# Products between different chunks of the gated recurrence through chunk states

## The chip, the cores and the metric

The kernel runs on one core of one Trainium2 chip. The metric is device time in microseconds (us); the figure for the kernel before is the median of 3 runs.

## The reference

One decoder layer: an RMSNorm, one combined projection, two mixers side by side (a gated linear recurrence and a sparse attention with an indexer that selects 128 keys per query), an output projection, then a SwiGLU feed-forward. There are 512 tokens of width 1024. The change touches only the gated recurrence, which has 4 heads with keys and values of width 128:

```python
def step(state, chunk):
    qb, kb, vb, gb = chunk
    b = jnp.cumsum(gb, axis=2)
    diff = b[:, :, :, None, :] - b[:, :, None, :, :]
    decay = jnp.exp(jnp.where(causal, diff, -jnp.inf))
    scores = jnp.einsum('bhtk,bhtsk,bhsk->bhts', qb, decay, kb)
    o = (jnp.einsum('bhts,bhsv->bhtv', scores, vb)
         + jnp.einsum('bhtk,bhkv->bhtv', qb * jnp.exp(b), state))
    b_last = b[:, :, -1:, :]
    new_state = (jnp.exp(b_last[:, :, 0, :])[..., None] * state
                 + jnp.einsum('bhsk,bhsv->bhkv', kb * jnp.exp(b_last - b), vb))
    return new_state, o
```

## The kernel before

**Staging.** Everything is written out by hand: five instruction streams (TensorE `pe`, VectorE `dve`, ScalarE `act`, GpSimd `pool`, SyncE `sp`) that meet only at semaphores. Each engine runs its own stream in order. The projection is cut into 33 groups, numbered `g` = 0 to 32, two to a chunk of weights. A group on TensorE is `project(g)`: 24 matmuls of 512 columns, three for each of 8 slices of the contraction (line 1157). Weights arrive as float32 in two `raw` buffers; ScalarE writes a rounded copy (`w_hi`, line 554), VectorE the remainder (`w_lo`, line 798).

**What hangs on the groups.** The other work of the mixers is attached to group numbers. On TensorE, after `project(g)`, comes the piece of the recurrence that belongs to `g`; VectorE and ScalarE have pieces between their evacuations of the groups. Seven levels of the recurrence (groups 14 to 20, `level`, line 1231) build the scores inside a chunk of 128 tokens, `Sd`. They leave `A`, the queries decayed from their chunk's start, and `kT`, the keys decayed to their chunk's end, both with the key width over the partitions. `eB` has the decay over each whole chunk.

**Between chunks.** Four chunks of 128 tokens have 6 pairs of different chunks (`PAIRS`). VectorE scales two operands (`chunk_ends`, lines 895 and 897) at group 21. TensorE makes the scores of each pair and head after group 22 (`between_chunks`, line 1255), ScalarE copies them to `So` (line 700), and after group 23 TensorE multiplies all scores with the values `V` (`recurrence_out`, line 1268). VectorE copies the result to `ya` (line 1069). ScalarE squares it at group 25 for the norm, scales it at 26 and 27, and TensorE turns it after group 29 (`turn_y`, line 1276).

**Other names.** `V`'s odd chunks lie in mirrored row order and come through two trips to HBM (lines 500 and 502). `silu_mul` (line 854) finishes a group of the gate on VectorE after ScalarE's sigmoid (line 619). `topk_round` (lines 860 and 861) is one of 48 rounds of the key selection on VectorE, spread over the groups by `topk_share`. GpSimd fetches bias tiles over `qT` and `kT` (line 507) once TensorE has read these. Attention starts at the last two groups.

Of the kernel before, what the change touches and what calls it, by code (L numbers as in the profile page):

```python
# [7 lines left out]
P = 128  # L8
# [3 lines left out]
ALU = mybir.AluOpType  # L12
ACT = mybir.ActivationFunctionType

HEADS_A, DK = 4, 128
# [19 lines left out]
def hymba_layer(nc, x, w_in, lb_logits, hgrn_gnorm, rel_bias, w_o, norm_pre_mix, norm_post_mix,  # L35
# [3 lines left out]
    TB = S // P  # L39
    KT = D // P  # L40
    FT = F // P
    W = HEADS_A * DK
# [35 lines left out]
    LEVELS = [1, 2, 4, 8, 16, 32, 64]  # L78

    G_L0 = first_group["i"] + 1  # L80
    LEVEL_AT = {G_L0 + l: l for l in range(len(LEVELS))}
    G_DIAG = G_L0 - 1
    G_ENDS, G_OFF, G_REC, G_YNORM, G_YTURN, G_YGATE = (G_L0 + len(LEVELS) + n for n in (0, 1, 2, 4, 8, 9))
    PAIRS = [(c, s) for c in range(TB) for s in range(c)]
    AHEAD = 3
    G_TOPK = first_group["f"] + 2
    UNITS = TB * HEADS_B
# [10 lines left out]
    with ExitStack() as ctx:  # L98
# [3 lines left out]
        def sem(name):  # L102
            return ctx.enter_context(nc.semaphore(name))
# [40 lines left out]
        def a1(o, n):  # L144
            return A1[:, o:o + n]
# [7 lines left out]
        V = a1(6144, 2048)  # L153
# [1 line left out]
        A = a1(19456, 2048)  # L155
        Vn = a1(21504, 1024).rearrange("p (m n) -> p m n", m=2)
        Sd = a1(12288, 2048).rearrange("p (c n) -> p c n", c=TB)
        So = a1(14336, 3072).rearrange("p (i n) -> p i n", i=len(PAIRS))
        UX, LX = a1(17408, 512), a1(17920, 512)
        xin = a1(18432, 4096).rearrange("p (t d) -> p t d", t=TB)  # L160
        rl = [a1(18432, 512), a1(18944, 512), a1(3072, 512)]
        DOT_BANK = (4, 5, 7)
# [73 lines left out]
        s_T = sem("block_decay")  # L236
        s_adv = sem("level_reached")
        s_Z = sem("level_operands")
        s_end = sem("chunk_ends_ready")
        s_lvl = sem("level_scores_psum")  # L240
        s_ma = sem("level_merged")
        s_vs = sem("odd_v_rows_stored")
        s_vm = sem("odd_v_rows_mirrored")
        s_vr = sem("odd_v_rows_landed")
        s_off = sem("offdiag_psum")
        s_ofs = sem("offdiag_sbuf")
        s_o = sem("hgrn_o_psum")
        s_half = sem("half_of_squares")
        s_ya = sem("hgrn_o_sbuf")
# [31 lines left out]
        def hb(t, h):  # L281
            return t[:, h * S:(h + 1) * S]
# [159 lines left out]
        def _(pool):  # L442
# [59 lines left out]
            pool.dma_start(V.rearrange("p (m e n) -> p m e n", e=2, n=W)[:, :, 1, :],  # L502
                           vmir.rearrange("m p n -> p m n")).then_inc(s_vr, 16)
            pool.wait_ge(s_gst, 16)
            pool.wait_ge(s_off, len(PAIRS))
            for h in range(HEADS_B):
                pool.dma_start(Bh[:, h, S - NEAR:S], bass.AP(tensor=gscr.tensor, offset=h * P * (NEAR + P) + P - 1,
                                                             ap=[[NEAR + P - 1, P], [1, NEAR]])).then_inc(s_bh, 16)
# [41 lines left out]
        def _(act):  # L550
# [120 lines left out]
            for g, (j, kind, c, m) in enumerate(groups):  # L671
                for u in indexer_beside(g):
                    n = (u // 8 + 2) * P
                    act.wait_ge(s_dot, u + 1)
                    if u >= 3:
                        act.wait_ge(s_sc, u - 2)
                    act.activation(rl[u % 3][:, 0:n], PS[:, DOT_BANK[u % 3], 0:n], ACT.Relu).then_inc(s_rl, 1)
                if j + 2 == AHEAD and last_of_chunk(g):
                    split(j + 2)
                if g == len(groups) - 2:  # L680
                    for i in range(3):
                        attend(i)
                    evac(g)
                    attend(3)
                elif g == len(groups) - 1:
                    for i in range(4, 8):
                        attend(i)
                    evac(g, (0,))
                    attend(8)
                    evac(g, (1,))  # L690
                else:
                    evac(g)
                if last_of_chunk(g) and j + 2 <= J_WO and j + 2 != AHEAD:
                    split(j + 2)
                if g + 1 in LEVEL_AT:
                    level_operands(LEVEL_AT[g + 1])
                if g == G_OFF:
                    for i in range(len(PAIRS)):
                        act.wait_ge(s_off, i + 1)
                        act.activation(So[:, i, :], PS[:, 4 + i % 4, :], ACT.Copy).then_inc(s_ofs, 1)  # L700
                if g in (G_YNORM + 1, G_YNORM + 2):
                    act.wait_ge(s_rs, norm("hgrn", 0))
                    for i in range(8 * (g - G_YNORM - 1), 8 * (g - G_YNORM)):
                        o = act.activation(ya[:, i * DK:(i + 1) * DK], ya[:, i * DK:(i + 1) * DK], ACT.Copy,
                                           scale=rstd[:, 16 + i:17 + i])
                    o.then_inc(s_yn, 1)
                if g == G_YNORM:
                    act.wait_ge(s_ya, TB)
                    for i in range(16):
                        if i == 8:  # L710
                            o.then_inc(s_half, 1)
                            act.wait_ge(s_half, 1)
                        o = act.activation(junk[:, i % 8 * DK:(i % 8 + 1) * DK], ya[:, i * DK:(i + 1) * DK],
                                           ACT.Square, accum_out=ss[:, 16 + i:17 + i])
                    o.then_inc(s_ss, 1)
# [71 lines left out]
        def _(dve):  # L787
# [78 lines left out]
            rounds = iter(range(48))  # L866

            def topk_share(g):
                if g < G_L0 - 1 or G_OFF <= g <= G_YNORM:
                    return (1, 2) if last_of_chunk(g) else (2, 1)  # L870
                return (1, 0) if g < G_L0 + 3 else (1, 1)

# [14 lines left out]
                        o = dve.copy_predicated(v, m, s)  # L887
                    o.then_inc(s_ma, 1)

            def chunk_ends():  # L890
                advance(len(LEVELS))
                dve.wait_ge(s_adv, len(LEVELS) + 1)
                dve.wait_ge(s_T, len(LEVELS))
                for h in range(HEADS_A):
                    dve.tensor_scalar(UX[:, h * P:(h + 1) * P], hb(A, h)[:, 3 * P:4 * P], eB[:, h, 2:3], None,
                                      ALU.mult)
                    o = dve.tensor_scalar(LX[:, h * P:(h + 1) * P], hb(kT, h)[:, 0:P], eB[:, h, 1:2], None,
                                          ALU.mult)
                o.then_inc(s_end, 1)

            def diagonal():
                dve.wait_ge(s_const, 3)
# [108 lines left out]
            for g, (j, kind, _, m) in enumerate(groups):  # L1011
# [4 lines left out]
                if g + 1 in LEVEL_AT:  # L1016
                    advance(LEVEL_AT[g + 1])
                if g == G_ENDS:
                    chunk_ends()
                if g == G_YGATE:  # L1020
                    y_gate()
                for u in indexer_beside(g):
# [34 lines left out]
                if g == first_group["q"] - 1:  # L1057
                    for h in range(HEADS_A):
                        evacuated(dve, first_group["f"] + h)
                        o = dve.tensor_scalar(hb(bT, h), hb(kT, h), lbw[:, 5, h:h + 1], lbw[:, 4, h:h + 1],  # L1060
                                              ALU.mult, ALU.add)
                    link(o)
                    for e in range(2):
                        o = dve.tensor_scalar(chunks_of(kT, e), in_row_order(bT, e), -1.0, 1.0, ALU.mult, ALU.add)
                    o.then_inc(s_f, 1)
                if g == G_REC:
                    for c in range(TB):
                        dve.wait_ge(s_o, c + 1)
                        dve.tensor_copy(ya[:, c * W:(c + 1) * W], PS[:, 4 + c, :]).then_inc(s_ya, 1)
# [84 lines left out]
        def _(pe):  # L1154
# [87 lines left out]
                                      hb(qT, h)[:, c * P:(c + 1) * P], start=True, stop=True)  # L1242
                    o.then_inc(s_lvl, 1)

            def between_chunks():
                pe.wait_ge(s_end, 1)
                for i, (c, s) in enumerate(PAIRS):
                    if i < 4:
                        pe.wait_ge(s_ma, TB + 2 * len(LEVELS) - (1, 0, 3, 2)[i])
                    else:  # L1250
                        pe.wait_ge(s_ofs, i - 3)
                    for h in range(HEADS_A):
                        q = UX[:, h * P:(h + 1) * P] if c == 3 and s < 2 else hb(A, h)[:, c * P:(c + 1) * P]
                        k = LX[:, h * P:(h + 1) * P] if c > 1 and s == 0 else hb(kT, h)[:, s * P:(s + 1) * P]
                        o = pe.matmul(PS[:, 4 + i % 4, h * P:(h + 1) * P], k, q, start=True, stop=True)  # L1255
                    o.then_inc(s_off, 1)

            def recurrence_out():
                pe.wait_ge(s_ofs, len(PAIRS))
                pe.wait_ge(s_ma, 2 * len(LEVELS) + TB)  # L1260
                for g in range(4):
                    evacuated(pe, first_group["i"] + g)
                pe.wait_ge(s_vr, 16)
                for c in range(TB):
                    for h in range(HEADS_A):
                        for s in range(c + 1):
                            S_t = Sd[:, c, :] if s == c else So[:, PAIRS.index((c, s)), :]
                            o = pe.matmul(PS[:, 4 + c, h * P:(h + 1) * P], S_t[:, h * P:(h + 1) * P],  # L1268
                                          V[:, s * W + h * DK:s * W + (h + 1) * DK], start=(s == 0), stop=(s == c))
                    o.then_inc(s_o, 1)  # L1270

            def turn_y():
# [114 lines left out]
            for g in range(2, len(groups)):  # L1387
                project(g)
                if g in LEVEL_AT:
                    level(LEVEL_AT[g])  # L1390
                elif g == G_DIAG:
                    diagonals()
                elif g == G_OFF:
                    between_chunks()
                elif g == G_REC:
                    recurrence_out()
                elif g == G_YTURN:
                    turn_y()
# [131 lines left out]
```

## Time and profile before

| | |
|---|---|
| median of 3 runs (lowest to highest) | 691.6 us (691.22 to 691.63) |
| span of the profiled execution, first to last instruction | 689.9 us |
| TensorE busy | 681.3 us (99%) |
| VectorE busy | 378.2 us (55%) |
| ScalarE busy | 263.5 us (38%) |
| GpSimd busy | 90.7 us (13%) |
| granted TensorE clock, mean | 0.998 |

The profiled execution has no time of its own beside its span. The median of the runs is 1.7 us above that span; this is the start and the end that the span leaves out, together with what differs from run to run. TensorE's rows overlap, since matmuls are pipelined: a row lasts longer than the distance from its start to the next row's start. Costs on TensorE are therefore read from the distances.

### The profile page before, as it was taken

Reading aid. Unit: us, or ns where it says so; the run is one execution under the profiler, and the core shown is the slowest. Engines: PE = TensorE matmul, PEld = TensorE weight load, DVE = VectorE, ACT = ScalarE, POOL = GpSimd, SP = SyncE. Lnnn points to the kernel's source line nnn. Section 1 sums busy time; section 2 is a strip of 40 time slices with the busy share of each in tenths; the row PEclk is TensorE's granted clock in tenths of the full one; section 3 lists DMA queues with packets and bytes.
Section 4 is the critical chain, followed back from the end, with each engine's and each line's share of the span. In section 5 each row is a group of like instructions: output and inputs, shape, how many; then the busy total and the mean of one; then the engine's idle time right before and its main releaser. Section 6 shows DMA issues by size and latency. Waiting matters only on the chain.

```text
span 689.9 us, 8564 instructions
## 1 busy us (share of the span) xinstructions
PE 681.3 (99%) x3465; PEld 576.9 (84%) x3465; DVE 378.2 (55%) x553; ACT 263.5 (38%) x413; POOL 90.7 (13%) x129
## 2 busy tenths in 40 slices
PE   8999999999999999999999999999999999999996
PEld 6878888888988889888988888888888888888885
DVE  6766999998678677348443434344333441212215
ACT  6656324544068676336331322313232131221212
POOL 4700400000416385002000000000000000000000
PEclk9999999999999999999999999999999999999999
DMA  8453133332522303150431233231323313233103
GB/s 265 129 175 97 26 100 116 105 113 62 184 62 63 120 2 123 65 180 0 154 122 62 66 117 103 80 123 61 123 85 98 123 61 123 70 114 116 68 0 122
DMA packets 49368, 68.59 MB, mean 99 GB/s; under 512 B 5041, under 2 KB 39857, under 8 KB 49330
## 3 DMA queue, kind: packets, MB, share of 16 engines
q1 hardware_dynamic: 45760, 60.16, 27.2%
q0 software_dynamic: 3280, 7.35, 3.0%
q8 instruction: 27, 0.44, 0.3%
q10 hardware_dynamic: 290, 0.55, 0.2%
q14 instruction: 11, 0.09, 0.0%
HBM read 65.40 MB, written 4.74 MB: 102 GB/s over the span
## 4 chain that ended last, share of the span: by engine, by line
PE 94%; DVE 2%; ACT 1%; issue 1%; DMA 1%; POOL 0%; DVEq 0%; POOLq 0%; SPq 0%
PE PS L1157 81%; PE PS L1369 2%; PE PS L1231 2%; PE PS L1268 1%; PE PS L1207 1%; PE PS L1206 1%; PE PS L1380 1%; PE PS L1303 1%; PE PS L1201 1%; PE PS L1255 1%; DMA A<-in_x_dram 1%; PE PS L1241 1%; ACT A L730 0%; DVE A L1089 0%; DVE A L1095 0%
## 5 line engine op out<-in xcount | busy, mean ns | idle before, releaser
L798 DVE TENSOR_TENSOR w_lo<-raw,w_hi 128x2048 fp32r<-128x2048 f32 x50 | 114.6, 2292 | 181.3 <-ACT w_hi L554 181.1
L1157 PE MATMUL PS<-hT_lo,w_hi 128*128 128x512 f32 (+2 forms) x568 | 213.9, 377 | 0.0
L1157 PE MATMUL PS<-hT_hi,w_lo 128*128 128x512 f32 (+2 forms) x568 | 212.7, 374 | 0.0
L1157 PE MATMUL PS<-hT_hi,w_hi 128*128 128x512 f32 (+2 forms) x568 | 212.7, 374 | 0.0
L554 ACT ACTIVATE w_hi<-raw 128x2048 fp32r<-128x2048 f32 x50 | 95.7, 1914 | 213.0 <-PE PS L1157 212.3
L1157 PEld LDWEIGHTS PS<-hT_hi,w_hi 128*128 128x128 f32 (+1 forms) x568 | 106.6, 188 | 19.7
L1157 PEld LDWEIGHTS PS<-hT_lo,w_hi 128*128 128x128 f32 (+1 forms) x568 | 106.7, 188 | 18.7 <-issue 0.2
L1157 PEld LDWEIGHTS PS<-hT_hi,w_lo 128*128 128x128 f32 (+1 forms) x568 | 106.6, 188 | 18.2
L1157 PE MATMUL PS<-w_hi,ff 128*128 128x512 f32 x352 | 108.4, 389 | 0.0
L1157 PEld LDWEIGHTS PS<-w_hi,ff 128*128 128x128 f32 x352 | 66.1, 188 | 13.8
L1157 PE MATMUL PS<-w_lo,ff 128*128 128x512 f32 x176 | 68.5, 389 | 0.0
L451 POOL TENSOR_TENSOR rstd<-ms,mhalf 128x1 f32<-128x1 f32 x16 | 10.2, 635 | 415.5 <-ACT ms L733 404.4
L1157 PE MATMUL PS<-w_lo,hT_hi 128*128 128x512 f32 x112 | 44.6, 398 | 0.0
L1157 PE MATMUL PS<-w_hi,hT_hi 128*128 128x512 f32 x112 | 43.7, 390 | 0.0
L1157 PE MATMUL PS<-w_hi,hT_lo 128*128 128x512 f32 x112 | 43.6, 389 | 0.0
L1118 DVE TENSOR_TENSOR A<-PS,A 128x512 f32<-128x512 f32 x22 | 15.2, 692 | 47.6 <-issue 27.6
L1157 PEld LDWEIGHTS PS<-w_lo,ff 128*128 128x128 f32 x176 | 33.0, 188 | 6.7
L860 DVE MAX8 top<-A 128x8 f32<-128x256 f32 (+2 forms) x48 | 26.7, 557 | 0.7
L934 DVE SCALAR_TENSOR_TENSOR QK<-PS,QK 64x512 fp32r<-64x512 f32 x33 | 22.7, 688 | 6.2 <-ACT QK L605 4.0
L861 DVE MATCH_REPLACE8 A<-top,A 128x256 f32<-128x256 f32 (+2 forms) x48 | 26.0, 542 | 0.0
L534 POOL TENSOR_TENSOR A<-A 128x256 f32<-128x256 f32 (+2 forms) x24 | 24.5, 1044 | 5.9 <-DVE nm L999 5.3
L1157 PEld LDWEIGHTS PS<-w_hi,hT_hi 128*128 128x128 f32 x112 | 21.0, 188 | 4.4
(179 smaller groups left out, 764.4 us busy)
## 6 DMA issues: line engine op xcount, KB each, us to landing
raw<-in_w_in_dram SPq DMA_DIRECT2D x15, 1024.0 KB, 5.8
raw<-in_w_gate_dram SPq DMA_DIRECT2D x11, 1024.0 KB, 5.3
raw<-in_w_up_dram SPq DMA_DIRECT2D x11, 1024.0 KB, 5.3
raw<-in_w_down_dram SPq DMA_DIRECT2D x11, 1024.0 KB, 4.9
raw<-in_w_o_dram SPq DMA_DIRECT2D x4, 1024.0 KB, 4.9
A<-in_x_dram SPq DMA_DIRECT2D x4, 512.0 KB, 6.4
A<-in_x_dram POOLq DMA_DIRECT2D x4, 512.0 KB, 5.4
out_dram<-A SPq DMA_DIRECT2D x8, 256.0 KB, 2.0
```

What stands on the lines that cost most here:

```text
L451: pool.tensor_tensor(rstd[:, col:col + 1], ms[:, col:col + 1], mhalf[:, 0:1], ALU.pow).then_inc(s_rs, 1)
L534: pool.tensor_tensor(BM[u % 3][:, 0:n], M, Bh[:, h, (TB - 1 - b) * P:S], ALU.subtract).then_inc(s_bm, 1)
L554: act.activation(w_split(j)[0], raw_view(j), ACT.Copy).then_inc(s_hi, 1)
L798: dve.tensor_tensor(lo, raw_view(j), hi.bitcast(F32), ALU.subtract).then_inc(s_lo, 1)
L860: link(dve.max(top8[:, :], SC[b]))
L861: link(dve.match_replace(SC[b], top8[:, :], SC[b], TAKEN))
L934: o = dve.scalar_tensor_tensor(out=t, in0=p, scalar=scale, in1=hi, op0=ALU.mult, op1=ALU.subtract)
L1118: dve.tensor_tensor(fraw[f % 2], PS[:, 2 + f % 2, :], sig[f % 2], ALU.mult).then_inc(s_fr, 1)
L1157: o = pe.matmul(out, lhs[a], rhs[b], start=(first and n == 0), stop=(last and n == 2))
L1201: o = pe.transpose(PS[:, bank + k // 4, (k % 4) * P:(k % 4 + 1) * P], src[:, k * P:(k + 1) * P], ident[:, :])
L1231: o = pe.matmul(PS[:, level_bank(l, p), h * P:(h + 1) * P], a, late(l)[:, m * P:(m + 1) * P], start=True, stop=True)
L1369: o = pe.matmul(PS[:, 4 + b % 2, h * DH:(h + 1) * DH], PT[u % 2][:, s * P:(s + 1) * P], av[:, s * W + h * DH:s * W + (h + 1) * DH], start= ...
```

## The change

The scores between different chunks go. In their place the keys `kT` of chunks 0 to 2 are turned (12 transposes after group 22), each chunk's turned keys are multiplied with its values (12 matmuls after group 23), and the three chunk states `St` are summed: the first is a copy on ScalarE, the second and third are `eB` times the state before plus the new product, on VectorE. `recurrence_out` moves from group 23 to group 24, and has for each chunk and head one product `Sd` by `V` and, from the second chunk on, one product `A` by the state. `G_YNORM` and all later numbers stay.

```diff
-    G_ENDS, G_OFF, G_REC, G_YNORM, G_YTURN, G_YGATE = (G_L0 + len(LEVELS) + n for n in (0, 1, 2, 4, 8, 9))
+    G_ENDS, G_KEYS, G_STATE, G_REC, G_YNORM, G_YTURN, G_YGATE = (G_L0 + len(LEVELS) + n for n in (0, 1, 2, 3, 4, 8, 9))
...
-            pool.wait_ge(s_off, len(PAIRS))
+            pool.wait_ge(s_kt, TB - 1)
...
-                if g == G_OFF:
-                    for i in range(len(PAIRS)):
-                        act.wait_ge(s_off, i + 1)
-                        act.activation(So[:, i, :], PS[:, 4 + i % 4, :], ACT.Copy).then_inc(s_ofs, 1)
+                if g == G_KEYS:
+                    for c in range(TB - 1):
+                        act.wait_ge(s_kt, c + 1)
+                        act.activation(Kn[:, c, :], PS[:, 4 + c, :], ACT.Copy).then_inc(s_kts, 1)
+                if g == G_STATE:
+                    act.wait_ge(s_kv, 1)
+                    act.activation(St[:, 0, :], PS[:, 4, :], ACT.Copy).then_inc(s_st0, 1)
...
-            def chunk_ends():
-                advance(len(LEVELS))
-                dve.wait_ge(s_adv, len(LEVELS) + 1)
+            def later_states():
                 dve.wait_ge(s_T, len(LEVELS))
-                for h in range(HEADS_A):
-                    dve.tensor_scalar(UX[:, h * P:(h + 1) * P], hb(A, h)[:, 3 * P:4 * P], eB[:, h, 2:3], None,
-                                      ALU.mult)
-                    o = dve.tensor_scalar(LX[:, h * P:(h + 1) * P], hb(kT, h)[:, 0:P], eB[:, h, 1:2], None,
-                                          ALU.mult)
-                o.then_inc(s_end, 1)
+                dve.wait_ge(s_st0, 1)
+                for c in range(1, TB - 1):
+                    dve.wait_ge(s_kv, c + 1)
+                    for h in range(HEADS_A):
+                        own = slice(h * P, (h + 1) * P)
+                        o = dve.scalar_tensor_tensor(out=St[:, c, own], in0=St[:, c - 1, own], scalar=eB[:, h, c:c + 1],
+                                                     in1=PS[:, 4 + c, own], op0=ALU.mult, op1=ALU.add)
+                    o.then_inc(s_st, 1)
+                    dve.wait_ge(s_st, c)
...
-            def between_chunks():
-                pe.wait_ge(s_end, 1)
-                for i, (c, s) in enumerate(PAIRS):
-                    if i < 4:
-                        pe.wait_ge(s_ma, TB + 2 * len(LEVELS) - (1, 0, 3, 2)[i])
-                    else:
-                        pe.wait_ge(s_ofs, i - 3)
+            def turn_keys():
+                pe.wait_ge(s_adv, len(LEVELS) + 1)
+                for c in range(TB - 1):
+                    pe.wait_ge(s_ma, TB + 2 * len(LEVELS) - (1, 0, 3)[c])
                     for h in range(HEADS_A):
-                        q = UX[:, h * P:(h + 1) * P] if c == 3 and s < 2 else hb(A, h)[:, c * P:(c + 1) * P]
-                        k = LX[:, h * P:(h + 1) * P] if c > 1 and s == 0 else hb(kT, h)[:, s * P:(s + 1) * P]
-                        o = pe.matmul(PS[:, 4 + i % 4, h * P:(h + 1) * P], k, q, start=True, stop=True)
-                    o.then_inc(s_off, 1)
+                        o = pe.transpose(PS[:, 4 + c, h * P:(h + 1) * P], hb(kT, h)[:, c * P:(c + 1) * P], ident[:, :])
+                    o.then_inc(s_kt, 1)
...
+            def chunk_states():
                 for g in range(4):
                     evacuated(pe, first_group["i"] + g)
                 pe.wait_ge(s_vr, 16)
+                pe.wait_ge(s_kts, TB - 1)
+                for c in range(TB - 1):
+                    for h in range(HEADS_A):
+                        o = pe.matmul(PS[:, 4 + c, h * P:(h + 1) * P], Kn[:, c, h * P:(h + 1) * P],
+                                      V[:, c * W + h * DK:c * W + (h + 1) * DK], start=True, stop=True)
+                    o.then_inc(s_kv, 1)
+
+            def recurrence_out():
+                pe.wait_ge(s_ma, 2 * len(LEVELS) + TB)
                 for c in range(TB):
+                    if c == 0:
+                        pe.wait_ge(s_st0, 1)
+                    else:
+                        pe.wait_ge(s_st, min(c, TB - 2))
                     for h in range(HEADS_A):
-                        for s in range(c + 1):
-                            S_t = Sd[:, c, :] if s == c else So[:, PAIRS.index((c, s)), :]
-                            o = pe.matmul(PS[:, 4 + c, h * P:(h + 1) * P], S_t[:, h * P:(h + 1) * P],
-                                          V[:, s * W + h * DK:s * W + (h + 1) * DK], start=(s == 0), stop=(s == c))
+                        o = pe.matmul(PS[:, 4 + c, h * P:(h + 1) * P], Sd[:, c, h * P:(h + 1) * P],
+                                      V[:, c * W + h * DK:c * W + (h + 1) * DK], start=True, stop=(c == 0))
+                        if c:
+                            o = pe.matmul(PS[:, 4 + c, h * P:(h + 1) * P], hb(A, h)[:, c * P:(c + 1) * P],
+                                          St[:, c - 1, h * P:(h + 1) * P], start=False, stop=True)
                     o.then_inc(s_o, 1)
```

On TensorE, between groups 22 and 23 and between 23 and 24, the kernel before has these rows (a row with x39 stands for 39 equal instructions; the words in brackets are the semaphores that the instruction waits for):

```order
L1255 MATMUL PS<-A 128x128 [waits level_merged,chunk_ends_ready]
L1255 MATMUL PS<-A 128x128 x3
...
L1255 MATMUL PS<-A 128x128 [waits offdiag_sbuf]
L1255 MATMUL PS<-A 128x128 x3
L1157 MATMUL PS<-hT_lo,w_hi 128x512 [waits proj_evacuated3,w_lo_ready]
...
L1268 MATMUL PS<-A 128x128 [waits proj_evacuated3,proj_evacuated2,proj_evacuated0,proj_evacuated1,odd_v_rows_landed,level_merged,offdiag_sbuf]
L1268 MATMUL PS<-A 128x128 x39
L1157 MATMUL PS<-hT_lo,w_hi 128x512 [waits proj_evacuated0,w_lo_ready]
```

The changed kernel has three places, after groups 22, 23 and 24 (its line 1257 is the transpose, 1267 keys by values, 1279 and 1282 the output, 1164 the projection):

```order
L1257 MATMUL PS<-ident,A 128x128 [waits level_merged,level_reached]
L1257 MATMUL PS<-ident,A 128x128 x3
...
L1267 MATMUL PS<-A 128x128 [waits proj_evacuated0,odd_v_rows_landed,proj_evacuated3,keys_turned_sbuf,proj_evacuated2,proj_evacuated1]
L1267 MATMUL PS<-A 128x128 x11
L1164 MATMUL PS<-hT_lo,w_hi 128x512 [waits proj_evacuated0,w_lo_ready]
...
L1279 MATMUL PS<-A 128x128 [waits first_state,level_merged]
L1279 MATMUL PS<-A 128x128 x3
L1279 MATMUL PS<-A 128x128 [waits later_states]
L1282 MATMUL PS<-A 128x128
```

The 24 and 40 matmuls in two places became 12 transposes, 12 matmuls and 28 matmuls in three; the wait for the values moved with the second piece, and the third piece waits for states from ScalarE and VectorE.

On VectorE, from the last step of the levels at group 21 to the evacuation of group 25, the kernel before has (854 is the gate's multiplication, 860 and 861 a round of the selection, 798 a weight split, 934 the evacuation of group 25):

```order
L967 TENSOR_TENSOR A<-A 128x8x64 x2
L895 TENSOR_SCALAR A<-A,eB 128x128 [waits block_decay,level_reached]
L897 TENSOR_SCALAR A<-A,eB 128x128
...
L854 TENSOR_TENSOR A<-PS,A 128x512 [waits silu_sigmoid_ready,dve_chain]
...
L1069 COPY A<-PS 128x512 [waits hgrn_o_psum,dve_chain]
L1069 COPY A<-PS 128x512 [waits hgrn_o_psum] x3
L860 MAX top<-A 128x8
...
L934 SCALAR_TENSOR_TENSOR QK<-PS,QK 64x512 [waits stack_hi_ready,dve_chain]
```

In the changed kernel the same stretch has (858 gate, 864 and 865 selection, 901 the states, 1076 the copy of the output, 802 the weight split, 939 the evacuation of group 25):

```order
L972 TENSOR_TENSOR A<-A 128x8x64 x2
L858 TENSOR_TENSOR A<-PS,A 128x512 [waits silu_sigmoid_ready]
...
L901 SCALAR_TENSOR_TENSOR A<-A,eB,PS 128x128 [waits first_state,chunk_key_value_psum,block_decay,dve_chain]
L901 SCALAR_TENSOR_TENSOR A<-A,eB,PS 128x128 x3
L901 SCALAR_TENSOR_TENSOR A<-A,eB,PS 128x128 [waits chunk_key_value_psum,later_states]
L901 SCALAR_TENSOR_TENSOR A<-A,eB,PS 128x128 x3
L864 MAX top<-A 128x8 [waits later_states]
L865 MATCH_REPLACE A<-top,A 128x512 [waits dve_chain]
...
L1076 COPY A<-PS 128x512 [waits hgrn_o_psum,dve_chain]
L1076 COPY A<-PS 128x512 [waits hgrn_o_psum] x3
L802 TENSOR_TENSOR w_lo<-raw,w_hi 128x2048 [waits w_hi_ready]
```

Eight scalings left group 21, eight state instructions came in at group 23 after two rounds of the selection, and the copy of the output moved to group 24, ahead of that group's weight split. The number of selection rounds at each group is the same.

## Rows read from the trace of the kernel before

**Rows 1.** The page: span, TensorE's busy time, its granted clock in 40 slices

```profile
span 689.9 us, 8564 instructions
...
PE 681.3 (99%) x3465; PEld 576.9 (84%) x3465; DVE 378.2 (55%) x553; ACT 263.5 (38%) x413; POOL 90.7 (13%) x129
...
PEclk9999999999999999999999999999999999999999
```

**Rows 2.** The waits of TensorE, longest and shortest: us, times, longest

```profile
PE PS L1283 <- POOL ident L458: 1.6, 1, 1.6
...
PE PS L1369 <- DVE A L323: 0.2, 1, 0.2
```

**Rows 3.** The chain that ended last: start us, us, what

```profile
155.61 10.90 PE PS L1157 x48
166.50 5.36 PE PS L1255 x48
171.86 5.46 PE PS L1157 x24
177.31 8.93 PE PS L1268 x80
186.25 32.66 PE PS L1157 x144
218.91 1.75 PE PS L1276 x16
```

**Rows 4.** Line 1276, the transposes: ns min/median/max, first and last start

```profile
L1276 PE MATMUL PS<-ident,A x16: 270/272/273, 218.7 to 220.4; 128*128 128x128 f32 x16
```

**Rows 5.** Busy time by stretch, around line 1276: the granted clock is third from the end

```profile
218.00:222.00 4.00, 4.00 (x27) 3.54 (x27) 2.72 (x3) 3.77 (x5) 2.32 (x3) 1.00 0.00 0
```

**Rows 6.** Timeline of VectorE: start us, us, instruction, idle time before it and its end

```profile
164.09 0.28 DVE L895 TENSOR_SCALAR A<-A,eB 128x128 f32<-128x128 f32 x1
...
165.66 0.68 DVE L854 TENSOR_TENSOR A<-PS,A 128x512 f32<-128x512 f32 x1
...
169.03 0.68 DVE L854 TENSOR_TENSOR A<-PS,A 128x512 f32<-128x512 f32 x1
...
171.14 2.29 DVE L798 TENSOR_TENSOR w_lo<-raw,w_hi 128x2048 fp32r<-128x2048 f32 x1
...
175.67 0.68 DVE L861 MATCH_REPLACE8 A<-top,A 128x512 f32<-128x512 f32 x1
178.05 0.69 DVE L854 TENSOR_TENSOR A<-PS,A 128x512 f32<-128x512 f32 x1 [1.71 <-ACT A L619]
...
181.68 1.89 DVE L1069 COPY A<-PS 128x512 f32<-128x512 f32 x3
186.28 0.69 DVE L1069 COPY A<-PS 128x512 f32<-128x512 f32 x1 [2.71 <-PE PS L1268]
...
192.44 0.69 DVE L854 TENSOR_TENSOR A<-PS,A 128x512 f32<-128x512 f32 x1 [4.08 <-ACT A L619]
...
194.55 2.29 DVE L798 TENSOR_TENSOR w_lo<-raw,w_hi 128x2048 fp32r<-128x2048 f32 x1
...
199.79 1.39 DVE L934 SCALAR_TENSOR_TENSOR QK<-PS,QK 64x512 fp32r<-64x512 f32 x2
```

**Rows 7.** Line 916 on VectorE: ns min/median/max, first and last start

```profile
L916 DVE SCALAR_TENSOR_TENSOR A<-PS,gn,A x4: 742/742/751, 224.4 to 226.4; 128x512 f32<-128x512 f32 x4
```

**Rows 8.** Timeline of ScalarE at groups 22 and 23

```profile
166.54 0.60 ACT L619 ACTIVATE A<-PS 128x512 f32<-128x512 f32 x1 [4.84 <-PE PS L1157]
167.03 1.90 ACT L554 ACTIVATE w_hi<-raw 128x2048 fp32r<-128x2048 f32 x1
168.83 2.77 ACT L700 ACTIVATE A<-PS 128x512 f32<-128x512 f32 x5
```

**Rows 9.** Timeline of GpSimd: the load of the mirrored values

```profile
145.35 0.77 POOL L502 DMA_DIRECT2D A<-odd_v_rows_mirror  x1 [14.67 <-DMA odd_v_rows_mirror<-odd_v_rows]
```

**Rows 10.** DMA issues: KB each, us from issue to landing

```profile
A<-odd_v_rows_mirror POOLq DMA_DIRECT2D x1, 512.0 KB, 6.1
```

More of the change, by code:

```diff
@@ L82, in hymba_layer @@
     G_DIAG = G_L0 - 1
-    G_ENDS, G_OFF, G_REC, G_YNORM, G_YTURN, G_YGATE = (G_L0 + len(LEVELS) + n for n in (0, 1, 2, 4, 8, 9))
-    PAIRS = [(c, s) for c in range(TB) for s in range(c)]
+    G_ENDS, G_KEYS, G_STATE, G_REC, G_YNORM, G_YTURN, G_YGATE = (G_L0 + len(LEVELS) + n for n in (0, 1, 2, 3, 4, 8, 9))
     AHEAD = 3
@@ L157, in hymba_layer @@
         Sd = a1(12288, 2048).rearrange("p (c n) -> p c n", c=TB)
-        So = a1(14336, 3072).rearrange("p (i n) -> p i n", i=len(PAIRS))
-        UX, LX = a1(17408, 512), a1(17920, 512)
+        Kn = a1(14336, 1536).rearrange("p (c n) -> p c n", c=TB - 1)
+        St = a1(15872, 1536).rearrange("p (c n) -> p c n", c=TB - 1)
         xin = a1(18432, 4096).rearrange("p (t d) -> p t d", t=TB)
@@ L238, in hymba_layer @@
         s_Z = sem("level_operands")
-        s_end = sem("chunk_ends_ready")
         s_lvl = sem("level_scores_psum")
@@ L244, in hymba_layer @@
         s_vr = sem("odd_v_rows_landed")
-        s_off = sem("offdiag_psum")
-        s_ofs = sem("offdiag_sbuf")
+        s_kt = sem("keys_turned_psum")
+        s_kts = sem("keys_turned_sbuf")
+        s_kv = sem("chunk_key_value_psum")
+        s_st0 = sem("first_state")
+        s_st = sem("later_states")
         s_o = sem("hgrn_o_psum")
@@ L868, in topk_share @@
             def topk_share(g):
-                if g < G_L0 - 1 or G_OFF <= g <= G_YNORM:
+                if g < G_L0 - 1 or G_KEYS <= g <= G_YNORM:
                     return (1, 2) if last_of_chunk(g) else (2, 1)
@@ L1018, in _ @@
                 if g == G_ENDS:
-                    chunk_ends()
+                    advance(len(LEVELS))
                 if g == G_YGATE:
@@ L1065, in _ @@
                     o.then_inc(s_f, 1)
+                if g == G_STATE:
+                    later_states()
                 if g == G_REC:
@@ L1243, in diagonals @@
                     o.then_inc(s_lvl, 1)
-            def between_chunks():
-                pe.wait_ge(s_end, 1)
-                for i, (c, s) in enumerate(PAIRS):
-                    if i < 4:
-                        pe.wait_ge(s_ma, TB + 2 * len(LEVELS) - (1, 0, 3, 2)[i])
-                    else:
-                        pe.wait_ge(s_ofs, i - 3)
-                    for h in range(HEADS_A):
-                        q = UX[:, h * P:(h + 1) * P] if c == 3 and s < 2 else hb(A, h)[:, c * P:(c + 1) * P]
-                        k = LX[:, h * P:(h + 1) * P] if c > 1 and s == 0 else hb(kT, h)[:, s * P:(s + 1) * P]
-                        o = pe.matmul(PS[:, 4 + i % 4, h * P:(h + 1) * P], k, q, start=True, stop=True)
-                    o.then_inc(s_off, 1)
-            def recurrence_out():
-                pe.wait_ge(s_ofs, len(PAIRS))
-                pe.wait_ge(s_ma, 2 * len(LEVELS) + TB)
+            def turn_keys():
+                pe.wait_ge(s_adv, len(LEVELS) + 1)
+                for c in range(TB - 1):
+                    pe.wait_ge(s_ma, TB + 2 * len(LEVELS) - (1, 0, 3)[c])
+                    for h in range(HEADS_A):
+                        o = pe.transpose(PS[:, 4 + c, h * P:(h + 1) * P], hb(kT, h)[:, c * P:(c + 1) * P], ident[:, :])
+                    o.then_inc(s_kt, 1)
+            def chunk_states():
                 for g in range(4):
@@ L1392, in _ @@
                     diagonals()
-                elif g == G_OFF:
-                    between_chunks()
+                elif g == G_KEYS:
+                    turn_keys()
+                elif g == G_STATE:
+                    chunk_states()
                 elif g == G_REC:
```

## The prediction

> **What bounds the kernel now.** I read the page first. TensorE is busy 681.3 of 689.9 us and its clock is granted in full in every slice [rows 1]. The reader is to see that no other engine can be the bound on average; whether one is so locally the waits tell. TensorE waits five times in all, 1.6 us the longest and 0.2 us the shortest, and none of the five lies at the recurrence's lines 1255 or 1268 [rows 2]. The chain that ended last says the same by place: from 155.61 to 220.66 us it is TensorE alone, one piece directly behind the other [rows 3]. So what the change is worth is first the TensorE time that it takes out of this stretch, and then whether one of its new waits opens a gap.
>
> **TensorE: what goes.** `between_chunks` is 24 matmuls and has 48 rows in the chain, `recurrence_out` is 40 matmuls and has 80 rows: a float32 matmul of 128 columns leaves two rows. They take 5.36 and 8.93 us [rows 3]. Per matmul that is 5.36/24 = 0.2233 and 8.93/40 = 0.2233 us, so the price is linear and the six waits inside the first piece cost nothing. Removed: 14.29 us.
>
> **TensorE: what comes.** 12 + 28 matmuls of the same type and size: 40 x 0.2233 = 8.93 us (2.68 for keys by values, 6.25 for the output). 12 transposes by the identity: line 1276 does 16 of the same size and type, with one row each, in 1.75 us [rows 3], so 0.109 each and 1.31 us. A third interruption of the projection: 48 of its matmuls take 10.90 us, 144 take 32.66, so 0.2267 each, and the 24 between the two old pieces take 5.46 instead of 5.44 [rows 3]; one more interruption costs 0.02 us. Sum 10.26 us, and the stretch gets 14.29 - 10.26 = **4.03 us shorter**.
>
> A single row of a transpose lasts 272 ns [rows 4], while 16 need 1.75 us. The start-to-start distance is the price here, because the rows overlap. The Trainium skill ("TensorE: Matmul & The Clock Gate", Part 4: PE-mode transpose) gives about 275 ns for one in a kernel's context, most of it access latency, and says that transposes do not count as activity for the clock. Taken as occupancy, its figure would make 3.30 us of 12 transposes and leave a gain of 2.0 us instead of 4.0; this is the second rival below. The trace agrees with it as a duration, not as a distance.
>
> **The new timetable of TensorE**, from the old times [rows 3]: transposes 166.50 to 167.81; group 23 to 173.27; keys by values to 175.95; group 24 to 181.41; output to 187.66. Group 25 then starts at 187.66, where before it started at 186.25 + 24 x 0.2267 = 191.69: the 4.03 us again.
>
> **New waits, one after the other.**
> - *Turned keys in SBUF, wanted at 173.27.* ScalarE has the sigmoid of group 22 at 166.54 and the weight copy from 167.03, and its copies of the old scores began at 168.83, five in 2.77 us [rows 8]. Three take 1.66 and end at 170.5. Spare 2.8 us.
> - *Values, wanted at 173.27 instead of 177.31.* The load is issued at 145.35 [rows 9] and lands 6.1 us later [rows 10], at 151.5. Spare 21 us.
> - *First state.* ScalarE copies it after 4 matmuls (174.16) and its sigmoid (about 174.0), in under 0.7 us; wanted at 178.4 by VectorE and at 181.41 by TensorE.
> - *Second and third state, on VectorE.* Without the eight scalings everything from 165.66 on moves forward by 165.66 - 164.09 = 1.57 us. The evacuation of group 22 then starts at 167.46, its sigmoid is done at 167.14; the weight split at 169.57, its other half is done at 168.93 [rows 6, 8]. The last round at group 22 ends at 176.35 - 1.57 = 174.78. Group 23's evacuation started 0.74 us after the group's end at 177.31 [rows 3, 6], so its data are there at 174.01 and it starts at 174.78. With two rounds it took 181.68 - 178.05 = 3.63 us [rows 6]. The states start at 178.41. Their instruction, 128 columns with one operand in PSUM, the trace does not have. From below the bound is the scaling of 128 columns, eight in 1.57 us, 0.20 each [rows 6]; from above line 916, the same operation on four times the columns, 0.74 [rows 7]. I take 0.21, since size and type are the scaling's. The second state is there at 179.3, the third at 180.1; TensorE wants them at 181.41 + 4 x 0.2233 = 182.30 and, eight matmuls later, at 184.09. Spare 3.0 and 4.0 us. At the upper bound they come at 181.4 and 184.4, and TensorE would wait 0.3 us.
>
> **What is queued behind these on VectorE.** One round (192.44 to 194.55 is an evacuation and a round, 2.11 us; with the 3.63 above a round is 1.52 and an evacuation 0.59 [rows 6]) to 181.6. Group 24's evacuation with its data at 182.15, a round, to 184.3. Copies of the output: the last chunk is finished at 187.66, its copy at about 188.3. Only then the weight split for group 27, to 190.6; TensorE wants it at 187.66 + 2 x 5.44 = 198.5. Spare 8 us; the loads behind it on SyncE's queue are released by this split, which came at 194.55 + 2.2 before, so they are early too. Two rounds, to 193.6. The evacuation of group 25 started at 199.79, 2.65 us after the group's end at 197.14 before; now the group ends at 193.11, ScalarE's half of the data needs about 1.3 us, and VectorE is free at 193.6: it starts at 194.5, 1.4 us behind the group. VectorE is thus no later against TensorE than before when the norm, the turn and attention come, and these keep their groups. The cover for all this is VectorE's idle time of 1.71, 2.71 and 4.08 us ahead of lines 854, 1069 and 854 [rows 6]: 8.5 us, of which 4.03 go with TensorE's time and about 0.1 with the net change of VectorE's own work (8 x 0.21 + 0.1 for two waits, less 1.57).
>
> GpSimd's eight bias loads are released at 167.8 by the transposes instead of at the end of the old scores. Nobody is waiting there for anything earlier, and they then lie ahead of the next weight load, not beside it. I cost them at nothing.
>
> **Sum.** 689.9 - 4.03 = 685.9 us of span. The median of the runs stands 1.7 us above the profiled span, so the forecast is **687.6 us**, own range 687.2 to 688.1 (0.3 us for the upper bound of the states, the rest for spread).
>
> **Rivals.**
> 1. *A partial wait.* One of the new waits (turned keys, spare 2.8; states, spare 3.0) is missed after all, by 1 to 2 us, for instance because a semaphore's way between engines or the state instruction is dearer than my rows say. 688.2 to 690.2 us. Chance 0.06.
> 2. *Transposes cost their full row.* 12 x 0.272 = 3.26 instead of 1.31 [rows 4]: 689.5 us. The trace speaks against it, 16 in 1.75 us. Chance 0.05.
> 3. *The time comes back as waiting.* TensorE is ahead by 4 us, and attention, whose probabilities times values (line 1369) have one of its five waits, on VectorE, swallows it: 691.6 us, no change. Against it: VectorE, ScalarE and GpSimd hang on the same groups and move forward too. Chance 0.04.
> 4. *Slower: states late.* VectorE runs in order and has selection rounds ahead of the states. If it reached them late, TensorE would stand at the output. To be slower by over 0.2% the stand must be over 4.03 + 1.38 = 5.4 us, so VectorE must come 3.0 + 5.4 = 8.4 us later than I have it, about five and a half rounds: 693.0 us and more. The trace shows it idle in this stretch. Chance 0.03.
> 5. *Slower: the clock.* In the stretch with few wide matmuls the granted clock falls from 2.4 to 1.2 GHz and doubles the price of the work under it; over 5.4 us of full-speed work must fall there. The trace has 1.00 around 16 transposes in a row [rows 5]. 693 us and more. Chance 0.01. The skill's rule on transposes and the clock, cited above, speaks for it.
> 6. *A larger gain*, down to 686 us, because TensorE's small waits in attention shrink with VectorE less behind. The one on VectorE is 0.2 us [rows 2], so it can't be much. Chance 0.03.
>
> The forecast itself has 0.78. The range 686.8 to 689.2 holds it, half of rival 1 and most of rival 6, about 0.83. The runs can tell some 0.2% (1.4 us) from no change; faster than 690.2 are the forecast, rivals 1, 2 and 6: 0.92; same 0.04; slower 0.04.
>
> **What would show it.** Right: pieces of 12, 24 and 56 rows in the chain with 1.3, 2.7 and 6.25 us, no wait of TensorE on lines 1267, 1279 or 1282, group 25 at 187.6, and no idle time of VectorE left ahead of group 24's copy beyond 3 us. Wrong: a wait of TensorE for ScalarE's or VectorE's states; transposes at 0.27 us distance; more waits between 230 and 275 us than before; a clock under 1.00 after 166 us.

## The result and the profile after

The changed kernel takes 687.55 us (median of 4 runs, 687.46 to 687.64), the kernel before 691.62 us (median of 4, 691.22 to 691.87): ratio 0.9942, 95% interval 0.9928 to 0.9956, faster by 4.07 us. The forecast was 687.6 us. The experiments ran on three chips, where the kernel before took 691.39 to 691.51 us. The changed kernel was not run again beside them, so a difference from 687.55 us is sure only to some 0.2 us; where the profiles show a difference more closely, it stands beside it. The profiled executions of two experiments (without the eight scalings, own-chunk products with the early split) were disturbed, 1387.8 us and 837.7 us long, so of those two only the other runs are used.

The page of the changed kernel: span, busy time and granted clock, against [rows 1].

```profile
span 685.7 us, 8492 instructions
...
PE 676.9 (99%) x3429; PEld 572.2 (83%) x3429; DVE 378.8 (55%) x553; ACT 262.7 (38%) x411; POOL 90.9 (13%) x129
...
PEclk9999999999999999999999999999999999999999
```

TensorE has 4.4 us less to do, the span is 4.2 us shorter, and no other engine's busy time has moved by a whole microsecond. The waits of TensorE, all of them, against [rows 2]:

```profile
PE PS L1297 <- POOL ident L459: 1.6, 1, 1.6
PE PS L1317 <- ACT hT_hi L559: 0.3, 1, 0.3
PE PS L1208 <- DVE A L813: 0.3, 1, 0.3
PE PS L1383 <- ACT A L658: 0.3, 1, 0.3
PE PS L1383 <- DVE A L324: 0.2, 1, 0.2
```

None is at the three new pieces (lines 1257, 1267, 1279 and 1282). The chain, against [rows 3]: start us, us, what.

```profile
155.20 10.90 PE PS L1164 x48
166.10 1.31 PE PS L1257 x12
167.41 5.49 PE PS L1164 x24
172.90 2.68 PE PS L1267 x24
175.58 5.46 PE PS L1164 x24
181.03 1.11 PE PS L1279 x10
182.15 0.22 PE PS L1282 x2
...
187.06 0.22 PE PS L1282 x2
187.28 27.22 PE PS L1164 x120
214.50 1.75 PE PS L1290 x16
```

Turning takes 1.31 us, keys by values 2.68, the output 187.28 - 181.03 = 6.25. From the first of these to the start of group 25 it is 187.28 - 166.10 = 21.18 us; before it was 166.50 to 191.69, 25.19 us. That is 4.01 us. The stretch began 0.40 us earlier in this execution, a difference from the first 21 us of the program, where the first input landed earlier (at 4.16 us, before at 5.95); behind group 25 the execution gave back 0.2.

The timeline of VectorE, against [rows 6]:

```profile
177.92 2.28 DVE L901 SCALAR_TENSOR_TENSOR A<-A,eB,PS 128x128 f32<-128x128 f32 x8
180.23 0.70 DVE L864 MAX8 top<-A 128x8 f32<-128x512 f32 x1
...
185.54 0.69 DVE L1076 COPY A<-PS 128x512 f32<-128x512 f32 x1 [0.35 <-PE PS L1282]
187.32 0.69 DVE L1076 COPY A<-PS 128x512 f32<-128x512 f32 x1 [1.09 <-PE PS L1282]
187.93 2.28 DVE L802 TENSOR_TENSOR w_lo<-raw,w_hi 128x2048 fp32r<-128x2048 f32 x1
...
194.09 0.68 DVE L939 SCALAR_TENSOR_TENSOR QK<-PS,QK 64x512 fp32r<-64x512 f32 x1 [0.96 <-ACT QK L606]
```

Of the idle time of 1.71, 2.71 and 4.08 us (8.5 in all) 2.4 us are left up to group 25's evacuation: 0.35, 1.09 and 0.96. By lines 1257 (the transposes, TensorE) and 901 (the states, VectorE), ns min/median/max:

```profile
L1257 PE MATMUL PS<-ident,A x12: 270/272/273, 165.9 to 167.1; 128*128 128x128 f32 x12
...
L901 DVE SCALAR_TENSOR_TENSOR A<-A,eB,PS x8: 343/344/349, 177.9 to 179.9; 128x128 f32<-128x128 f32 x8
```

### The profile page after: what moved, and what is told of

Its sections match the earlier page's. It is cut to its first block, busy times and chain, and to the rows that moved or that the text cites. A ratio compares the mean times of both kernels' runs of the same rounds, so it can differ in the third digit from the quotient of the medians.

```text
span 685.7 us, 8492 instructions
## 1 busy us (share of the span) xinstructions
PE 676.9 (99%) x3429; PEld 572.2 (83%) x3429; DVE 378.8 (55%) x553; ACT 262.7 (38%) x411; POOL 90.9 (13%) x129
## 4 chain that ended last, share of the span: by engine, by line
PE 95%; DVE 2%; ACT 1%; DMA 0%; issue 0%; POOL 0%; DVEq 0%; POOLq 0%
PE PS L1164 83%; PE PS L1383 2%; PE PS L1238 2%; PE PS L1214 1%; PE PS L1213 1%; PE PS L1394 1%; PE PS L1317 1%; PE PS L1208 1%; PE PS L1279 1%; PE PS L1248 1%; ACT A L734 1%; DMA A<-in_x_dram 0%; PE PS L1282 0%; PE PS L1267 0%; DVE A L1096 0%; DVE A L1102 0%
```

## The experiments

The theory is that the gain is TensorE's removed time and nothing else, with every new wait hidden. The rivals: the new place or VectorE's lighter order gives part of it; a transpose costs its full row; the spares are not there.

**The output one group later, alone** (kernel before).

```diff
-(G_L0 + len(LEVELS) + n for n in (0, 1, 2, 4, 8, 9))
+(G_L0 + len(LEVELS) + n for n in (0, 1, 3, 4, 8, 9))
```

> The kernel before with one edit of the change alone: the output products are issued one group later (after group 24 instead of 23), 40 matmuls as before. Theory (only TensorE's removed work counts): 691.6 us, within 0.3 us of before, the piece of 80 rows stays 8.93 us, no wait of TensorE. Rival (the new place is part of the gain, since VectorE and ScalarE get an easier order): 1 us or more faster than before.

Measured: 692.01 us against 691.42, ratio 1.0009 (95% interval 1.0000 to 1.0018). Its chain:

```profile
166.38 5.36 PE PS L1255 x48
171.74 10.89 PE PS L1157 x48
182.63 8.93 PE PS L1268 x80
191.56 27.22 PE PS L1157 x120
```

From 166.38 to group 25 at 191.56 it is 25.18 us, as before. The move gives nothing. The 0.6 us more (within 0.3 was expected, so this part of the expectation missed) do not lie in this stretch, and are at the edge of what the runs tell.

**Each key turned twice** (changed kernel).

```diff
+                        pe.transpose(PS[:, 4 + c, h * P:(h + 1) * P], hb(kT, h)[:, c * P:(c + 1) * P], ident[:, :])
                         o = pe.transpose(PS[:, 4 + c, h * P:(h + 1) * P], hb(kT, h)[:, c * P:(c + 1) * P], ident[:, :])
```

> The changed kernel with each of the 12 transposes of the keys issued twice, 24 in all. Theory (a transpose costs the distance of 0.109 us): 1.31 us more, 688.9 us. Rival (it costs its row of 0.272 us, or an own pipeline fill): 3.3 us more, 690.8 us.

Measured: 688.79 us, 1.24 more than 687.55; 1.31 were expected, 3.3 by the full row. In its chain the 24 transposes begin at 166.07, and the projection goes on behind them:

```profile
168.69 5.46 PE PS L1164 x24
```

That is 168.69 - 166.07 = 2.62 us for 24, 0.109 each as before. The distance is the price.

**Turned by an ordinary matmul** (changed kernel).

```diff
-                        o = pe.transpose(PS[:, 4 + c, h * P:(h + 1) * P], hb(kT, h)[:, c * P:(c + 1) * P], ident[:, :])
+                        o = pe.matmul(PS[:, 4 + c, h * P:(h + 1) * P], hb(kT, h)[:, c * P:(c + 1) * P], ident[:, :],
+                                      start=True, stop=True)
```

> The changed kernel with the 12 transposes as ordinary float32 matmuls by the identity. Theory: each then has two rows and costs 0.223 instead of 0.109 us, 1.37 us more, 688.9 us, the piece is 24 rows of 2.68 us. Rival (transposing and multiplying cost the same, a transpose is a matmul): no change, 687.6 us.

Measured: 689.13 us, 1.58 more (1.37 expected). The piece in its chain:

```profile
166.74 2.68 PE PS L1257 x24
```

24 rows of 2.68 us in place of 12 of 1.31 are 1.37 us, as expected. The rest of the 1.58 lies outside the stretch or in the spread of the runs: in this execution the piece began at 166.74, 0.64 us later than in the changed kernel, and that was already so where the projection starts (21.01 against 20.37). So the transposing form is worth 1.37 us of the gain; with an ordinary matmul some 2.7 of the 4.0 us would be left.

**Keys turned after group 23** (changed kernel).

```diff
-                elif g == G_KEYS:
+                elif g == G_STATE:
                     turn_keys()
-                elif g == G_STATE:
                     chunk_states()
```

> The changed kernel with the keys turned after group 23, directly ahead of the products of keys and values, which need ScalarE's copies. Theory (the group between the two hides the copies): TensorE now waits for the third copy; chunks are turned at 0.44, 0.87 and 1.31 us, copies of 0.52 us follow with some 0.2 us between engines, the last lands near 2.4 us, so TensorE waits 1.1 us: 688.6 us. Rival (the wait is taken up elsewhere, or the place does not matter): 687.6 us.

Measured: 688.65 us (five runs, 688.40 to 690.26), 1.10 more. Its wait (us, times, longest), and the timeline of TensorE:

```profile
PE PS L1267 <- ACT A L701: 0.9, 1, 0.9
```

```profile
171.55 1.47 PE L1257 MATMUL PS<-ident,A 128*128 128x128 f32 x12
173.90 2.92 PE L1267 MATMUL PS<-A 128*128 128x128 f32 x24 [0.88 <-ACT A L701]
```

From the start of the first transpose to that of the first product it is 173.90 - 171.55 = 2.35 us instead of 1.31, so TensorE comes 1.04 us later; the 0.88 is counted from the end of the last transpose's row. The group between turning and using is what hides ScalarE's copies, and it is worth 1.1 us. Behind this wait the clock stayed in full:

```profile
174.00:177.00 3.00, 3.00 (x26) 2.96 (x27) 2.90 (x6) 0.84 (x2) 3.00 (x7) 1.00 1.10 378
```

**States one, three and five rounds later** (changed kernel). `topk_share` gets, for one, three and five rounds:

```diff
             def topk_share(g):
+                if g == G_STATE:
+                    return 3, 0
...
+                if g in (G_STATE, G_REC):
+                    return (5, 0) if g == G_STATE else (0, 1)
...
+                if g in (G_STATE, G_REC):
+                    return (7, 0) if g == G_STATE else (0, 0)
```

> The changed kernel with the third selection round of group 23 ahead of the state sums instead of behind them, so the sums come one round (1.52 us) later on VectorE. Theory (the second state has 2.8 us to spare in the profile after): no change, 687.6 us, no wait of TensorE on the output. Rival (the states are already at their limit): 1 us or more slower.

> The changed kernel with five selection rounds ahead of the state sums instead of two, so they come 3 x 1.52 = 4.56 us later. Theory (spare 2.8 us, a stand short enough for the clock): one wait of 1.7 us, granted clock 1.00 behind it, 689.3 us. Rival (any stand costs the clock too, as the 4.75 us stand did): the matmuls behind it at twice their distance for about 3.5 us, 691.2 us.

> The changed kernel with seven selection rounds ahead of the state sums instead of two and none at the rest of groups 23 and 24: the sums come 5 x 1.52 = 7.6 us later. Theory (spare 2.8 us, then each us late is a us of TensorE): one wait of TensorE for VectorE of 4.8 us at the second chunk of the output, 692.3 us, so slower than the kernel before. Rival (TensorE makes the time good later, in attention): 689 us or less.

Measured: 687.74, 689.45 and 695.15 us. The first two are as the theory has them (687.6 and 689.3), the third is 2.9 us above its 692.3. The waits of TensorE in the kernels with three and with five rounds:

```profile
PE PS L1281 <- DVE A L903: 1.7, 1, 1.7
```

```profile
PE PS L1281 <- DVE A L903: 4.7, 1, 4.7
```

Both waits have the size that the spare gives (1.7 and 4.8). This spare of 2.8 us is read from the profile after: the second state's four sums end at 177.92 + 4 x 0.29 = 179.1, and TensorE reaches the second chunk of the output at 181.03 + 4 x 0.2233 = 181.9. By the code the products of that chunk read the first state, not the second. What they wait for is their PSUM bank, which holds keys by values until VectorE has summed it; another order of banks could widen the spare, which no run tests. What is more in the third is the clock behind the stand. Busy time by stretch, the granted clock third from the end; first with three rounds, then with five:

```profile
182.00:184.00 2.00, 0.36 (x3) 0.36 (x4) 1.93 (x7) 1.47 (x1) 0.00 (x0) 1.00 0.00 0
184.00:186.00 2.00, 2.00 (x21) 2.00 (x20) 1.97 (x6) 0.00 (x0) 0.00 (x0) 1.00 0.03 8
```

```profile
182.20:187.00 4.80, 0.11 (x1) 0.00 (x0) 4.63 (x11) 1.65 (x1) 0.00 (x0) 1.00 0.00 0
187.00:188.50 1.50, 1.44 (x7) 1.44 (x7) 1.43 (x6) 0.00 (x0) 0.00 (x0) 0.53 0.00 0
188.50:190.20 1.70, 1.70 (x9) 1.70 (x9) 0.98 (x2) 0.00 (x0) 0.00 (x0) 0.50 0.04 10
190.20:192.00 1.80, 1.80 (x16) 1.80 (x16) 0.69 (x1) 0.00 (x0) 0.00 (x0) 0.92 0.00 0
```

After 4.75 us without work TensorE came back at 1.2 GHz; two rows of the output took 0.43 us instead of 0.22 until 190.4, and the 24 matmuls behind the wait 194.31 - 187.06 = 7.25 instead of 5.36 us: 1.9 us more. With the wait that is 6.65 of the 7.2 us by which this execution's span (692.9 us) is longer than that of the changed kernel; 0.4 us more lie in its first 21 us. After the stand of 1.7 us the clock stayed at 1.00.

**The stand filled** (changed kernel, states five rounds late). Work that nobody uses, in a free bank, ahead of TensorE's wait; once 40 transposes, once 20 float32 matmuls.

```diff
                     else:
+                        keep_busy(7, 40 if c == 1 else 0)
...
+                        for _ in range(20 if c == 1 else 0):
+                            pe.matmul(PS[:, 7, 0:P], ident[:, :], ident[:, :], start=True, stop=True)
                         pe.wait_ge(s_st, min(c, TB - 2))
```

> The changed kernel with the state sums five rounds late, and TensorE's wait ahead of the second chunk of the output filled with 40 transposes of the identity into a free bank (4.4 us of work that nobody uses). Theory (the granted clock fell to 0.5 because TensorE stood, and transposes keep it up as any work does): the wait shrinks to 0.4 us, clock 1.00, 1.9 us less than with the empty stand of 695.15 us, 693.2 us. Rival (transposes do not count as activity for the clock; so the Trainium skill, TensorE: Matmul & The Clock Gate, Part 4): clock 0.5 behind them as before, 695.2 us.

> The same with 20 float32 matmuls of the identity with itself (4.5 us) in place of the 40 transposes. Theory and rival agree here: clock 1.00 behind them, 693.2 us. If this run holds the clock and the one with transposes does not, transposes do not count; if neither does, the fall has another cause than the stand.

Measured: 693.06 and 692.90 us, 2.1 and 2.25 less than with the empty stand. Timeline and stretches of the kernel with the transposes, then a stretch of the one with the matmuls:

```profile
182.28 4.53 PE L1300 MATMUL PS<-ident 128*128 128x128 f32 x40
187.20 0.49 PE L1282 MATMUL PS<-A 128*128 128x128 f32 x2 [0.39 <-DVE A L903]
```

```profile
186.00:188.00 2.00, 1.61 (x15) 1.37 (x14) 1.94 (x8) 0.00 (x0) 0.00 (x0) 1.00 0.00 0
188.00:190.00 2.00, 2.00 (x21) 2.00 (x20) 1.97 (x5) 0.00 (x0) 0.00 (x0) 1.00 0.00 0
```

```profile
188.00:190.00 2.00, 2.00 (x21) 2.00 (x20) 1.97 (x6) 0.00 (x0) 0.00 (x0) 1.00 0.00 0
```

The states are as late as with the empty stand (TensorE goes on at 187.20, there at 187.06), the clock is 1.00, and the time is 2 us shorter. So the fall came from the stand, and transposes kept the granted clock up here as matmuls did.

**Own-chunk products only** (kernel before; `between_chunks` and ScalarE's copies go, and in `recurrence_out`):

```diff
-                        for s in range(c + 1):
+                        for s in (c,):
```

> The kernel before without the scores of pairs of chunks and without their products with the values: 24 + 24 matmuls fewer; all products between different chunks are left out of the output. Theory (TensorE's time alone counts, 0.2233 us a matmul): 10.7 us less than before, 680.9 us. It bounds what any way of carrying chunks can give: the change has 4.03 of these 10.7 us. Rival (other engines take over as the bound below some 688 us): 684 us or more, with waits of TensorE.

Measured: 681.99 us against 691.51, 9.5 less; 10.7 were expected. Its waits have one that no kernel above has:

```profile
PE PS L1155 <- DVE w_lo L796: 1.1, 1, 1.1
```

TensorE stands until 203.47 for a weight split of VectorE that began at 201.13, behind a selection round. In the first group behind it 24 matmuls take 5.78 us instead of 5.46, though the granted clock reads 1.00; why is not shown. These 1.4 us are about what is missing in this execution; in the medians it is 1.2 us. In this execution part of VectorE's lateness is a split at group 22 that took longer than its 2.29 us; the timelines of VectorE and of GpSimd at that time:

```profile
170.93 3.45 DVE L796 TENSOR_TENSOR w_lo<-raw,w_hi 128x2048 fp32r<-128x2048 f32 x1
```

```profile
170.28 1.94 POOL L510 COPY A<-far 128x2048 f32<-128x2048 f32 x1
```

**The same with that split ahead of the round.**

```diff
             def topk_share(g):
+                if g == G_YNORM + 1:
+                    return 0, 2
```

> The kernel before with own-chunk products only (all products between different chunks are left out of the output), and the selection round of group 26 behind that group's weight split instead of ahead of it. Theory (in the run with own-chunk products alone TensorE waited 1.1 us for this split because VectorE's order had run out of slack): the split comes 1.5 us earlier, the wait goes, 680.7 us. Rival (VectorE is short of time as a whole): the wait moves to a later split or into attention, 682.0 us.

Measured: 682.08 us against 691.39. The theory falls: the order of this one split does not bring the time back. Whether the wait moved to a later split, as the rival has it, no profile shows. So what keeps the last 1.2 us of the 10.7 from coming stays open.

**Without the eight scalings** (kernel before; lines 895 and 897 go, the products read `A` and `kT`).

> The kernel before without VectorE's eight scalings at the chunk ends; the products use the unscaled queries and keys, so the decay over chunks in between is left out. Theory (VectorE's 1.57 us are hidden): no change, 691.6 us. Rival (part of the gain came from the work taken off VectorE): 1 us or more faster.

Measured: 691.81 us against 691.51, ratio 1.0004 (0.9995 to 1.0013). The work taken off VectorE gave nothing.

## Why the prediction was right

- **What bounds the kernel.** Right: TensorE alone, no gap in the stretch before or after.
- **The sum on TensorE.** Forecast 4.03 us, read 4.01. Each of the three terms is exact: 1.31, 2.68, 6.25. That a transpose costs its distance was argued from 16 of them and is shown by doubling them (2.62 us for 24 in the chain, 1.24 us more in time) and by the ordinary form (2.68 us for 12). The two rivals that would have put part of the gain elsewhere, the later place and the lighter VectorE, gave nothing when tried alone.
- **The third interruption.** Forecast 0.02 us. The 24 matmuls behind the transposes took 5.49, those behind keys by values 5.46. Over 5.44 undisturbed that is 0.07 for two interrupted groups, where the kernel before has 0.02 for one: 0.05 in place of 0.02, too little to matter.
- **The timetable of VectorE.** The states were forecast to start at 178.41. They started at 177.92, or 178.3 with the 0.4 us by which everything was early. Group 25's evacuation was forecast 1.4 us behind the group; it started at 194.09, the group ended at 187.28 + 5.44 = 192.72, so 1.4. Two smaller statements do not hold. VectorE's idle time was to shrink from 8.5 us by 4.1; it shrank by 6.1, since the states cost 0.6 more and group 25's evacuation came 1.3 us closer behind its group, as the forecast's own numbers (2.65 and 1.4) have it. And GpSimd's bias loads were to lie ahead of the next weight load: they were issued from 167.97 to 172.30, the weight load at 171.36, so in part beside it. No wait of TensorE followed from either.
- **The state instruction.** Mis-sized: 0.21 forecast, eight in 180.23 - 177.92 = 2.31 us, 0.29 each, rows of 344 ns. It lies between the two bounds, 0.20 and 0.74, and took 0.3 us of the second state's spare and 0.6 of the third's; the time does not see it.
- **The spares.** For the states, one round later is free and three cost 1.7 us of wait, so the spare is 4.56 - 1.7 = 2.9 us against 3.0 forecast. For the turned keys the profile has ScalarE's copies end at 168.44 + 1.57 = 170.01 and TensorE want them at 172.90, a spare of 2.9 against 2.8; turning without the group between costs 1.1 us.
- **The rivals.** Transposes at full row, a partial wait, time given back in attention and a larger gain did not happen: TensorE's two waits in attention are 0.3 and 0.2 us as before. The price of the slower rival was wrong, however: it was said that the stand must be over 5.4 us. The stand of 4.75 us already made the kernel 3.6 us slower than before, since the clock fell behind it. The sum had the stand at its length alone; it left out the 1.9 us that the clock costs behind it. The rival of the clock was tied to a stretch with few wide matmuls, which kept 1.00; the clock fell behind a stand, so late states and the clock are one rival and not two.
- **Where the rule may end.** The gain was TensorE's removed time here. With all 10.7 us of work between chunks removed, 9.5 came, and the profile has TensorE waiting 1.1 us for VectorE. VectorE's idle time may run out there; but the one remedy tried did not help, so this is not shown.

## What to carry to other kernels

On an engine that is busy without a gap, count its instructions and price each by the distance from start to start, not by the length of its row; then the gain is the difference, to 0.02 us in this stretch (4.03 forecast, 4.01 read), as long as the other engines keep up. Put what one engine hands to another a whole block of independent work apart: here one projection group of 5.46 us hid three copies that cost 1.1 us when it was not between. Work out for each new wait how late its producer may be, and price a long miss at more than its length: the stand of 1.7 us cost only itself, the one of 4.75 us cost 1.9 us more in a stretch at half the clock.

## What was not expected of the hardware

- Behind a stand of 4.75 us the granted clock was 0.53 and 0.50 for the next 3 us and then back at 1.00; behind stands of 1.7 and 0.9 us it stayed at 1.00. In the stand itself the row reads 1.00.
- 40 transposes in the stand kept it at 1.00, as 20 float32 matmuls did (693.06 and 692.90 us). The Trainium skill ("TensorE: Matmul & The Clock Gate", Part 4: PE-mode transpose) says that a transpose does not count as activity in the same way. This case does not bear that out for keeping a clock that is already granted in full; whether transposes alone would raise a low clock no run shows.
- A weight split on VectorE that usually takes 2.29 us took 3.45 us in the run with own-chunk products, one of 50 there, where GpSimd's copy of 128x2048 ran beside it. The copy had begun 0.65 us ahead of the split, and the split ended 174.38 - 172.22 = 2.16 us after it, as if it had been held up until then. Another split of the same run (at 80.60) kept 2.29 us beside additions of GpSimd that began after it (at 80.77). Whether the copy was the cause was not tested.
